# Two row orders of an expert's first weight matrix: pairs of rows in four blocks, or eight rows per partition

## What was changed

The order of the rows of `w_up` in SBUF, and with it the order of the columns of `ot` in the gather. Nothing else is changed; on every engine the instructions stay the same in number, size and order. Four lines of the function `two_rows` go, so that the loop's lines on TensorE, VectorE and ScalarE have numbers lower by four.

- Before, unit u of the expert is the rows 256u to 256u + 255: partition p holds the rows 256u + 2p and 256u + 2p + 1. After, partition p holds the rows 8p + 2u and 8p + 2u + 1. Each partition still gets 16 KB in a row. From partition to partition the source moves on by 16 KB before (the unit is one block of 2 MB) and by 64 KB after.
- The 128 columns of a stationary operand of the gather stand two numbers apart in `ot` before (8 bytes), eight numbers apart after (32 bytes).

```diff
-            up = a["w_up"][0].rearrange("e (u p k) n -> e u p (k n)", u=4, p=P)
+            up = a["w_up"][0].rearrange("e (p k) n -> e p (k n)", p=P)
...
             def load_unit(e, u):
 
                 dst = slot[WSLOT[u]]
                 if u < 4:
-                    src = up[e, u]
+                    src = up[e, :, UNIT * u:UNIT * (u + 1)]
...
-            def two_rows(t):
-
-                return ot[:, t, :].rearrange("p (u m k) -> p u k m", u=4, k=2)
-
             def gather(j):
 
                 for n in range(4):
                     for t in range(NTT):
-                        lhs = two_rows(t)[:, (4 * j + n) // 2, (4 * j + n) % 2, :]
+                        lhs = ot[:, t, :].rearrange("p (m k) -> p k m", k=KT)[:, 4 * j + n, :]
                         last = pe.matmul(bank[4 + j][:, n * P:(n + 1) * P], lhs, G[:, t, :], start=t == 0, stop=t == NTT - 1)
```

## The program it belongs to

```python
x = x + moe(rmsnorm(x), w_router, b_router, w_up, b_up, w_down, b_down)
# for each expert e, over the rows xe of the tokens that chose it:
gu   = xe @ w_up[e] + b_up[e]                    # w_up[e]: 1024 x 2048
gate = min(gu[:, :1024], 7)
up   = clip(gu[:, 1024:], -7, 7)
act  = (up + 1) * gate * sigmoid(1.702 * gate)
y_e  = act @ w_down[e] + b_down[e]               # w_down[e]: 1024 x 1024
# out[token] += gate weight of (token, e) * y_e; after it a final rmsnorm
```

## Baseline

| | before |
|---|---|
| median of 3 runs | 1337.32 us (1332.22 to 1339.24) |
| the profiled execution | 1339.24 us, span 1337.5 us |
| TensorE busy (matmul records) | 1278.5 us, 96% |
| TensorE weight loads | 634.4 us, 47% |
| VectorE, ScalarE, GpSimd busy | 28%, 17%, 5% |
| read from HBM | 428.91 MB, 324 GB/s over the span |

### One profiled run, no edit

How to read it: one execution, slowest core, us unless ns; L and a number is a source line. 1 busy time by engine, 2 the same in 40 slices (tenths; PEclk the granted TensorE clock), 3 DMA queues, 4 the chain that set the end, 5 groups by cost and what they waited for, 6 DMA issues and landing times.

```text
span 1337.5 us, 16035 instructions
## 1 busy us (share of the span) xinstructions
PE 1278.5 (96%) x6413; PEld 634.4 (47%) x6413; DVE 380.7 (28%) x825; ACT 223.0 (17%) x458; POOL 73.0 (5%) x113
## 2 busy tenths in 40 slices
PE   5999999798999999999999999999999999999997
PEld 3767897676533434343434434343434434343433
DVE  2576862624331120202021220202021221202023
ACT  2144332402001111110101111110101111110102
POOL 5010012123100000000000000000000000000000
PEclk9999997889899999999999999999999999999999
DMA  9332010338599999999999999999999999999990
GB/s 264 120 100 97 6 64 1 117 138 302 194 387 420 409 419 410 409 400 417 424 419 416 414 418 410 411 421 408 425 409 415 409 423 416 410 415 409 419 385 37
DMA packets 74983, 434.18 MB, mean 325 GB/s; under 512 B 8126, under 2 KB 14346, under 8 KB 58572
## 3 DMA queue, kind: packets, MB, share of 16 engines
q1 hardware_dynamic: 73820, 430.11, 79.8%
q0 software_dynamic: 1136, 3.71, 1.0%
HBM read 428.91 MB, written 4.88 MB: 324 GB/s over the span
## 4 chain that ended last, share of the span: by engine, by line
PE 88%; DVE 8%; issue 1%; ACT 1%; POOL 1%; DMA 0%; DVEq 0%; SPq 0%; ACTq 0%; POOLq 0%
PE bank L876 33%; PE bank L896 16%; PE bank L909 8%; PE bank L862 7%; PE bank L856 5%; PE bank L525 4%; PE bank L617 3%; PE bank L807 3%; PE bank L473 2%; PE bank L637 1%; PE bank L674 1%; DVE xb L1363 1%; PE bank L683 1%; DVE xb L1359 1%; PE bank L604 1%
## 5 line engine op out<-in xcount | busy, mean ns | idle before, releaser
L876 PE MATMUL bank<-ring,xb 128*64 128x512 f32 x2048 | 444.9, 592 | 0.0
L876 PEld LDWEIGHTS bank<-ring,xb 128*64 128x64 f32 x2048 | 147.3, 137 | 292.2 <-issue 292.2
L1359 DVE TENSOR_SCALAR xb<-bank 128x512 f32<-128x512 f32 x32 | 22.1, 692 | 755.3 <-PE bank L876 755.3
L896 PE MATMUL bank<-ring,zg 128*64 128x512 f32 x1024 | 225.2, 592 | 0.0
L896 PEld LDWEIGHTS bank<-ring,zg 128*64 128x64 f32 x1024 | 73.5, 137 | 146.2 <-issue 146.2
L909 PEld LDWEIGHTS bank<-zg,ob 128*128 128x128 f32 x816 | 100.3, 199 | 13.3 <-issue 13.3
L909 PE MATMUL bank<-zg,ob 128*128 128x128 f32 x816 | 104.9, 286 | 0.0
L856 PE MATMUL bank<-xb,bT 128*128 128x512 f32 (+1 forms) x204 | 98.4, 611 | 5.8 <-DVE qkv L1378 4.5
L1614 ACT ACTIVATE zg<-xb 128x512 f32<-128x512 f32 x32 | 20.2, 630 | 459.3 <-DVE xb L1359 459.3
L862 PE MATMUL bank<-hT 128*64 128x512 f32 x384 | 94.9, 601 | 0.8 <-ACT xb L1609 0.8
L525 PE MATMUL bank<-hT,ring 128*128 128x288 f32 x320 | 81.0, 414 | 0.0
(11 more groups left out here) (344 smaller groups left out, 898.6 us busy)
## 6 DMA issues: line engine op xcount, KB each, us to landing
ring<-in_w_up SPq DMA_DIRECT2D x128, 2048.0 KB, 12.7
ring<-in_w_down SPq DMA_DIRECT2D x64, 2048.0 KB, 10.3
ring<-in_w_in SPq DMA_DIRECT2D x7, 2048.0 KB, 8.9
ring<-in_w_out SPq DMA_DIRECT2D x2, 2048.0 KB, 7.9
ring<-in_state_gdn SPq DMA_DIRECT2D x4, 512.0 KB, 9.8
out<-ring POOLq DMA_DIRECT2D x1, 2048.0 KB, 12.2
xb<-in_x_prompt SPq DMA_DIRECT2D x1, 1024.0 KB, 5.0
sls<-in_state_gla SPq DMA_DIRECT2D x4, 256.0 KB, 6.9
```

The source lines that it names most:

```text
L876: last = pe.matmul(bank[g][CAP * h:CAP * (h + 1), :], xeT[:, k, q * CAP:(q + 1) * CAP], w[:, kk, g, h, :], start=False, stop=k == KT - 1, ...
L896: last = pe.matmul(bank[3][CAP * h:CAP * (h + 1), :], aT[:, k, CAP * (u - 4):CAP * (u - 3)], w[:, k, h, :], start=False, stop=u == 5 and k ...
L1359: v.tensor_scalar(gu[:, 0], bank[0][:], 7.0, None, ALU.min).then_inc(sems["gu_ok"], 1)
```

## Measured

Change in run time: +7.1%.

The changed kernel takes 1432.26 us in the median of four runs (1427.08 to 1434.36), the kernel before 1337.15 us in the four beside them (1332.22 to 1339.24). The ratio is 1.0708, with a 95% interval of 1.0678 to 1.0738: 95 us slower, by 7.1%.

What follows compares the result with a forecast made beforehand. The prediction took TensorE, busy 96% of the span, as the bound, with weight loads pacing the gather. Loads added 92.2 us in the loop and 4.0 us ahead: 1337.3 + 96 = 1433 us, range 1334 to 1480.

Steps and rivals of the forecast that it cites:

- The price of a load: Gather's weight loads: reading at 32 bytes instead of 8 adds 120 ns to each of 816 loads.
- the upper bound: Gather's loads: at most 135 ns more each, from line 909's longest load of 331 ns against its median; 110 us altogether.
- What a record shows: Trace of the gather: median load near 316 ns (196 + 120), with 242 ns from record to record.
- The sum: Both places of the gather's loads: 92.2 us more in the loop and 4.0 us ahead of it, 96 us together.
- The step of 8 bytes costs nothing: Gather's loads before the change: a step of 8 bytes costs no more than 4, 193 ns at both.
- The transfers at 0: Loads of w_up at the 64 KB pitch: no time added, with 29 us as the bound if the gather stays fast.
- their cover: Loop: the slower gather makes a pair 66.5 us, hiding wholly any slower w_up transfers, at most 62.5 us a pair.
- The slack of the queue: Loop's weight transfers: at 431 GB/s a pair's loads take 58.4 us, leaving 2.3 us of slack per pair.
- rival D: Loop: only the transfers are slower, and they set the pace below 415 GB/s; 1366 us at 390 GB/s; chance 0.04.
- Rival A: Behind the longer gathers the clock falls, costing 32 to 56 us over 16 pairs; 1478 us; chance 0.26.

Runs made afterwards that it cites:

- the probe: Kernel before, with each of the gather's eight blocks reading its stationary operand at another step, 4 to 96 bytes; loads took 192, 197 and 261 ns at the first three.

## Looking back

### Why the prediction was right, and where its steps missed

**The price of a load** was the step that decided, and it held: 120 ns more for each record, from 122 to 242 ns, measured 242. That it is the loads of the gather and nothing else is shown (gather only 1428.89 us, transfers only 1336.96 us). The size was in part luck. I had chosen it between bounds of 0 and 135 ns by a halved pace "at four times that distance", and distance is not the reason: at twice the distance the pace is halved already, and a step of three numbers pays half. Nor does the upper bound show a slow read: its 331 ns stand at a clock of 0.50, where records followed each other at about 200 ns (15 in 3.00 us) and not at 242. So its nearness to the 335 ns of the changed kernel tells nothing of the read. What fits in place of the distance is the count of pieces. The Trainium skill (Advanced Engine Details and Errata, SBUF Cachelines) says that SBUF has lines of 16 bytes and that at least two hits on a line are needed to absorb the access latency. The runs agree: with two or more columns on each line the loads take 192 and 197 ns, with one 312 to 350 ns. 238 ns from record to record at a step of four, (5.87 - 0.40) / 23, are 1.86 ns for each of 128 lines.

**What a record shows** missed: the median load was to be 316 ns and is 335. A load's record grew by 139 ns while the spacing grew by 120; the overlap of neighbouring records grew with it, from 74 to 93 ns. So the growth of the durations isn't the growth of the time.

**The sum.** In the loop 92.2 us were expected. It runs from 352.82 to 1324.08 us before, and in the changed kernel here:

```profile
340.07 11.73 PE L905 MATMUL bank<-zg,ob 128*128 128x128 f32 x48
...
354.31 7.90 PE L876 MATMUL bank<-ring,xb 128*64 128x512 f32 x36
...
1416.13 5.53 PE L856 MATMUL bank<-xb,bT 128*128 128x512 f32 x12 [1.36 <-ACT xb L1618]
```

1061.82 - 971.26 = 90.6 us, 118 ns a record. The first gather took 11.73 us (11.6 forecast; 7.60 in the earlier trace rows). So the two parts that the change touches grew by 90.6 + 4.1 = 94.7 us. The work ahead of them, which the change doesn't touch, was 2.6 us shorter in this execution (the gather starts at 340.07 instead of 342.70), so that the spans differ by 92.1 us. 1433 us forecast, 1432.26 measured.

**The step of 8 bytes costs nothing** missed by a little: 2.94 us against 3.09 for a run of the gather, of which the loop gets back 2.4 us. I had compared the shortest load of one line with the mean of another; the probe has both on the same footing, 192 and 197 ns.

**The transfers at 0** held, and their cover wasn't needed: the run with the new transfers alone took 1336.96 us. The slack of the queue was mis-sized: I took the densest ten microseconds, 431 GB/s, and had 2.3 us for a pair; over 900 us it moves 422, and the slack of the kernel before is 60.7 - 59.6 = 1.1 us. So rival D would have begun once the queue lost 2% of the rate that it can hold, not 4%.

**Rival A**, a falling clock, got 0.26. It did not happen. The run with 64 moving columns shows it in a kernel close by, at a price (31 us by the pair length) just under the 32 to 56 us.

### What to carry to other kernels

Where a weight load paces a stretch, count the 16-byte pieces of SBUF that its columns lie on: in float32 a step of up to two numbers costs little (192 and 197 ns), three cost 261, four and more the full 312 to 350. If a layout of weights in HBM can be chosen freely, choose it so that the on-chip operand is read with neighbouring columns, as long as the transfers allow it. Here they did: runs of 16 KB came in at 422 GB/s at either pitch, and with neighbouring columns, whose weights come in runs of 8 KB, TensorE waited for no transfer either (25.17 MB in 60.56 us, 416 GB/s). And before taking work off a busy engine, look at what it covers: with the gather almost gone the kernel gained nothing.

### What the runs showed of the hardware that I had not expected

- The moving operand pays too: 128 and 115 ns for a record at steps of one and two numbers, 170 at three, 233 at eight, about 1.8 ns for each 16-byte piece from three on.
- With loads of 335 ns, matmuls of 128 columns kept the clock at 1.00 and matmuls of 64 columns let it fall to 0.50 in each pair, though the engine was busy without a gap in both.
- Two patterns of `w_up`, blocks of 2 MB in one piece and rows of 16 KB at a pitch of 64 KB, both move 422 GB/s when the queue is the pace.
